# Differential attention in two halves of the heads, set among the q k v and w_o products

### What is the reference?

```
qkv = rms_norm(x) @ w_qkv                        # 1024 x 3072: q, k, v
q, k = rms_norm(q, q_norm), rms_norm(k, k_norm)  # per 64 columns
q, k = rope(first 16 of each 64 columns)
for head h, softmax parts c = 0, 1:
    p[c] = softmax(q[h, c] @ k[h, c].T / 8, causal)
o[h] = (p[0] - lam * p[1]) @ v[h]                # 256 x 128
o = rms_norm(o, subln) * (1 - lambda_init)       # per 128 columns
x = x + o @ w_o                                  # 1024 x 1024
```

### What does the change do?

q k v chunks are made in the order q, k, v of the first four heads, then of the last four. The attention steps of the first four heads run between quarter-chunks ("units", 12 matmuls) of the second three chunks, and four of the eight units of w_o run among the steps of the last four heads. VectorE scales keys only, by their inverse norms; the inverse norms of the queries and the 1/8 go into the scale of the exponential, the gains into the eviction of the transposes, the rotation takes only 16 of 64 columns with gains folded in. The mask is added in PSUM, and the exponential reads PSUM. Inverse roots come from GpSimd. The two parts of the scores have a PSUM bank each. The squares of o are summed while it is evicted. The w_ada tiles: 20 in the feed-forward, 4 in the q k v products.

```diff
-QKV_PAIRS = [(IN_BIG + 18432, IN_BIG + 20480), (IN_BIG + 22528, IN_BIG + 14336)]
+QKV_PAIRS = [(IN_BIG + 16384, IN_BIG + 18432), (IN_BIG + 20480, IN_BIG + 22528)]
+QKV_ORDER = [0, 2, 4, 1, 3, 5]
+QKV_UNITS = [(c, j, m) for c in QKV_ORDER[3:] for j in range(2) for m in range(2)]
+W_O_UNITS = [(c, 0, m) for c in range(2) for m in range(2)]
...
+    def chunk(c, m):
+        add(("qkv", c, m), "av"[m], {0: 4, 4: 6}.get(c, 0) + m)
+
+    def scores(i):
+        for c in range(2):
+            add(("diff", "scores", i, c), "e", 2 + 2 * (i % 2) + c)
+
+    def step(i, end, first=0):
+        if i + 2 < end:
+            scores(i + 2)
+        if i < end:
+            add(("diff", "weightsT", i), "a", 6)
+        if i > first:
+            add(("diff", "values", i - 1), "a", 7)
+
+    for c in QKV_ORDER[:3]:
         for m in range(TT):
-            add(("qkv", c, m), "av"[m])
-    add(("mod", 2), "v")
-    for u in range(8):
-        add(("qkT", u), "av"[u % 2])
-    attention_fills(plan, "diff", 16)
+            chunk(c, m)
+    add(("mod", 2), "v", 4)
+    for u in range(4):
+        add(("qkT", u), "av"[u % 2], 2 + u)
+    scores(0)
+    scores(1)
+    for i in range(9):
+        c, j, m = QKV_UNITS[i + 2]
+        if j:
+            chunk(c, m)
+        step(i, 8)
+    chunk(*QKV_UNITS[11][::2])
+    for u in range(4, 8):
+        add(("qkT", u), "av"[u % 2], u - 2)
+    scores(8)
+    scores(9)
+    for i in range(8, 17):
+        if i == 10:
+            for u in range(2):
+                add(("oT", u), "v", u)
+        step(i, 16, 8)
...
-                    b = fill(pe, (tag, "scores", i))
-                    first = mm(b[:, 0:w], lhs(g, 0, m), rhs(g, 0, w), start=True, stop=True)
...
+            def unit(name, j, m, signal_half=True):
+
+                if j == 0:
+                    open_banks[name, m] = fill(pe, name + (m,))
+                b = open_banks[name, m]
+                high, low = split_half(pe, name + (j,))
+                t = slice(m * P, (m + 1) * P)
+                for k in range(4):
+                    x = 4 * j + k
+                    signal = (filled if j else first_half_used if m else None) if k == 3 else None
+                    three_passes(b, XTH[:, x, t], high[:, k, :], XTL[:, x, t], low[:, k, :], x == 0, x == KD - 1, signal)
...
+            def scores(i):
+
+                h, m = DIFF_STEPS[i]
+                w = (m + 1) * P
+                qk = QKT[h // 4]
+                b = [fill(pe, ("diff", "scores", i, c)) for c in range(2)]
+                for c in range(2):
+                    r = slice(64 * c, 64 * c + 64)
+                    mm(b[c][:, 0:w], qk[r, h % 4, m * P:(m + 1) * P], qk[r, 4 + h % 4, 0:w],
+                       start=True, stop=True).then_inc(filled, 1)
...
+            def step(i, end, first=0):
+
+                if i + 2 < end:
+                    scores(i + 2)
+                if i < end:
+                    weights_transposed(i)
+                if i > first:
+                    values(i - 1)
...
+            qkv_unit(0)
             modulation(2)
-            pe.wait_ge(qk_ready, 1)
-            pe.wait_ge(diff_ready, 1)
-            to_channels(("qkT",), 8, lambda u: [(P, (2 * j + m) * P, QKVB[:, m, (2 * u + j) * P:(2 * u + j + 1) * P])
-                                                for j in range(2) for m in range(TT)])
-            wait_taken(pe, ("qkT", 6))
-            wait_taken(pe, ("qkT", 7))
-            attention("diff", DIFF_STEPS, 0, weights,
-                      lambda h, c, m: QKT[64 * c:64 * c + 64, h, m * P:(m + 1) * P],
-                      lambda h, c, w: QKT[64 * c:64 * c + 64, 8 + h, 0:w],
-                      lambda b, c, k: AT[:, b, k * P:(k + 1) * P], PT,
-                      lambda h, c, k: QKVB[:, k, 2048 + h * P:2048 + (h + 1) * P], P)
+            heads_to_channels(0)
+            qkv_unit(1)
+            scores(0)
+            scores(1)
+            for i in range(9):
+                qkv_unit(i + 2)
+                step(i, 8)
+            qkv_unit(11)
+            heads_to_channels(1)
+            scores(8)
+            scores(9)
+            for i in range(8, 17):
+                if i == 10:
+                    o_to_channels((0, 1))
+                if i in (11, 12, 15, 16):
+                    if i == 11:
+                        wait_taken(pe, ("oT", 1))
+                    c, j, m = W_O_UNITS[(11, 12, 15, 16).index(i)]
+                    unit(("w_o", c), j, m)
+                step(i, 16, 8)
+            wait_taken(pe, ("mod", 2))
             mod_gate(0)
-            pe.wait_ge(o_ready, 1)
-            to_channels(("oT",), 4, lambda u: [(P, (2 * j + m) * P, OA[:, m, (2 * u + j) * P:(2 * u + j + 1) * P])
-                                               for j in range(2) for m in range(TT)])
-            by_token(("w_o", 0), ("w_o", 0), BANK, transposed(("oT",)))
-            by_token(("w_o", 1), ("w_o", 1), BANK, lambda j: columns_after(j, "moe", ("w_o", 0, 1)))
+            o_to_channels((2, 3))
+            wait_taken(pe, ("oT", 3))
+            unit(("w_o", 0), 1, 0)
+            unit(("w_o", 0), 1, 1)
+            unit(("w_o", 1), 1, 0)
+            wait_taken(pe, ("w_o", 0, 1))
+            x_columns("moe", 0)
+            unit(("w_o", 1), 1, 1)
...
-                    if 1 < c < last_c:
-                        ada(1)
+                    ada(1)
...
+            def scaled(hf):
+
+                v.wait_ge(diff_roots, hf + 1)
+                keys = QKVB[:, :, D + hf * BANK:D + (hf + 1) * BANK].rearrange("p m (g w) -> p m g w", w=64)
+                roots = v3(s_qk[:, 32 * hf + 16:32 * hf + 32], TT)
+                V(tt_(keys, keys, bc(roots, 3, [P, TT, 8, 64]), MUL))
+                for q in range(2):
+                    x = QKVB[:, :, q * D + hf * BANK:q * D + (hf + 1) * BANK].rearrange("p m (g w) -> p m g w", w=64)
+                    x1, x2 = x[:, :, :, 0:8], x[:, :, :, 8:16]
+                    t = [ROT[:, i, q] for i in range(4)]
+                    for i, a in enumerate((x1, x2, x2, x1)):
+                        V(tt_(t[i], a, bc(ROPE[:, q, :, i, :], 2, [P, TT, 8, 8]), MUL))
+                    V(tt_(x1, t[0], t[1], SUB))
+                    V(tt_(x2, t[2], t[3], ADD), diff_ready if q else None)
...
+            def masked(i):
+
+                h, m = DIFF_STEPS[i]
+                w = (m + 1) * P
+                take(v, ("diff", "scores", i, 1))
+                at0 = (2 + 2 * m) * BANK
+                x = bank[:, at0:at0 + 2 * BANK].rearrange("p (c k) -> p c k", c=2)[:, :, 0:w]
+                if i >= 2:
+                    v.wait_ge(exps, i - 1)
+                V(tt_(x[:, :, w - P:w], x[:, :, w - P:w], bc(cst("future")[:, P:], 1, [P, 2, P]), ADD))
+                V(d.tensor_reduce(s_nm[:, i % 2, :], x, AX, ALU.max, negate=True))
+                at1 = 32 * (h // 4) + 8 * m + 2 * (h % 4)
+                V(tt_(s_nm[:, i % 2, :], s_nm[:, i % 2, :], s_qk[:, at1:at1 + 2], MUL), maxima)
+
+            def weighted(i):
+
+                m = DIFF_STEPS[i][1]
+                w = (m + 1) * P
+                v.wait_ge(exps, i + 1)
+                V(d.reciprocal(s_rcb[:, i % 2, :], s_sm[:, i % 2, :]))
+                V(tt_(s_rcb[:, i % 2, 1:2], s_rcb[:, i % 2, 1:2], s_lam[:, 2:3], MUL))
+                if i >= 2:
+                    v.wait_ge(filled, PLAN.filled(("diff", "weightsT", i - 2)))
+                a = AT[:, i % 2, 0:w]
+                V(ts(a, EE[:, i % 2, 0, 0:w], s_rcb[:, i % 2, 0:1], None, MUL))
+                V(stt(a, EE[:, i % 2, 1, 0:w], s_rcb[:, i % 2, 1:2], a, MUL, ADD), weights)
...
+            def o_norm(hf):
+
+                v.wait_ge(o_roots, hf + 1)
+                a = v3(s_mean, TT)[:, :, 4 * hf:4 * hf + 4]
+                o = OA[:, :, hf * BANK:(hf + 1) * BANK].rearrange("p m (g w) -> p m g w", w=P)
+                V(tt_(o, o, bc(a, 3, [P, TT, 4, P]), MUL), o_scaled)
...
+            for i in range(9):
+                if i < 8:
+                    weighted(i)
+                if i + 1 < 8:
+                    masked(i + 1)
+                c, j, m = QKV_UNITS[i + 2]
+                if (j, m) == (1, 1):
+                    qkv_out(c)
+                if i % 2 == 0 and i < 6:
+                    low_to(tile(9 + i // 2))
+                if i == 3:
+                    sums(1, 0)
+                elif i == 6:
+                    sums(1, 1)
+                elif i == 7:
+                    scaled(1)
...
+            o_sums_of(0)
+            heads_out(1)
+            masked(8)
+            for i in range(8, 16):
+                weighted(i)
+                if i + 1 < 16:
+                    masked(i + 1)
+                if i == 8:
+                    o_norm(0)
+                elif i == 9:
+                    low_to(tile(14))
+                elif i == 10:
+                    x_out(("oT",), lambda i: s_subg, units=(0, 1))
+                elif i == 11:
+                    low_to(tile(15))
+            o_sums_of(1)
```

(208 more changed lines are left out.)

225 lines of the change are left out of this document (137 added, 88 removed).

### What does the profiler show before the change?

One profiled execution on the slowest core, in us unless ns is written; L12 is line 12 of the kernel. 1 busy time (PEld: TensorE's weight loads), 2 busy tenths in 40 slices (PEclk: granted clock), 3 DMA queues, 4 the chain that ended last, 5 costly groups with the idle time before them and its releaser, 6 DMA issues. The chain is left out here.

```text
span 2159.8 us, 25533 instructions
## 1 busy us (share of the span) xinstructions
PE 1952.9 (90%) x9324; PEld 1632.3 (76%) x9324; DVE 1575.0 (73%) x1447; ACT 1177.9 (55%) x1235; POOL 108.8 (5%) x107
## 2 busy tenths in 40 slices
PE   8759978999958799999999999999999989778967
PEld 7648867888745678888888888888888878567656
DVE  6687355787876479989888898988888975546544
ACT  5411214443435457767767667667766754565363
POOL 1000000010130000000000000000000000300040
PEclk9868659999975789999999999999999999679968
DMA  7300005887720279999999999999999944104410
GB/s 260 103 1 1 30 20 183 284 310 266 277 101 1 108 270 376 336 373 350 366 343 365 372 339 375 335 378 344 364 349 358 380 139 170 59 20 149 141 40 20
DMA packets 161947, 489.00 MB, mean 226 GB/s; under 512 B 8178, under 2 KB 13427, under 8 KB 161745
## 3 DMA queue, kind: packets, MB, share of 16 engines
q1 hardware_dynamic: 153536, 458.21, 58.2%
q0 software_dynamic: 8336, 29.81, 3.9%
HBM read 485.36 MB, written 2.62 MB: 226 GB/s over the span
## 5 line engine op out<-in xcount | busy, mean ns | idle before, releaser
L2135 DVE TENSOR_TENSOR expert_weights_low<-BIG,expert_weights_high 128x2048 fp32r<-128x2048 f32 x336 | 750.4, 2286 | 57.0 <-ACT expert_weights_high L2607 56.9
L2607 ACT ACTIVATE expert_weights_high<-BIG 128x2048 fp32r<-128x2048 f32 x336 | 625.6, 1922 | 66.8 <-DMA BIG<-in_o_moe_up 37.8
L1091 PE MATMUL bank<-expert_weights_high,expert_x_high 128*128 128x512 f32 x896 | 352.2, 393 | 2.4 <-DVE expert_x_low L2200 2.3
L1093 PE MATMUL bank<-expert_weights_low,expert_x_high 128*128 128x512 f32 x896 | 349.6, 390 | 0.0
L1092 PE MATMUL bank<-expert_weights_high,expert_x_low 128*128 128x512 f32 x896 | 349.6, 390 | 0.0
L1656 DVE TENSOR_TENSOR weights_at<-BIG,weights_at 128x2048 fp32r<-128x2048 f32 (+2 forms) x100 | 219.6, 2196 | 136.5 <-ACT weights_at L2380 135.2
L2380 ACT ACTIVATE weights_at<-BIG 128x2048 fp32r<-128x2048 f32 (+2 forms) x100 | 183.6, 1836 | 219.2 <-PE bank L1093 48.6
L1091 PE MATMUL bank<-weights_at,x_high 128*128 128x512 f32 (+2 forms) x608 | 239.4, 394 | 12.1 <-DVE weights_at L1656 4.3
L1092 PE MATMUL bank<-weights_at,x_low 128*128 128x512 f32 (+2 forms) x608 | 236.9, 390 | 0.0
L1093 PE MATMUL bank<-weights_at,x_high 128*128 128x512 f32 (+2 forms) x608 | 236.5, 389 | 0.0
L1091 PEld LDWEIGHTS bank<-expert_weights_high,expert_x_high 128*128 128x128 f32 x896 | 168.6, 188 | 36.9 <-DVE expert_x_low L2200 2.4
(11 more groups left out here) (381 smaller groups left out, 2554.1 us busy)
## 6 DMA issues: line engine op xcount, KB each, us to landing
BIG<-in_o_moe_gate SPq DMA_DIRECT2D x112, 1024.0 KB, 5.2
BIG<-in_o_moe_up SPq DMA_DIRECT2D x112, 1024.0 KB, 5.6
BIG<-in_o_moe_down SPq DMA_DIRECT2D x112, 1024.0 KB, 5.3
BIG<-in_w_ada POOLq DMA_DIRECT2D x48, 512.0 KB, 4.9
BIG<-in_w_in SPq DMA_DIRECT2D x20, 1024.0 KB, 5.1
BIG<-in_o_w_qkv SPq DMA_DIRECT2D x12, 1024.0 KB, 7.0
BIG<-in_e_w_in SPq DMA_DIRECT2D x10, 1024.0 KB, 5.6
BIG<-in_e_ffn_gate SPq DMA_DIRECT2D x10, 1024.0 KB, 5.1
```

The source lines that it names most:

```text
L1091: mm(b, high_l, high_r, start=start, stop=False, skip_group_check=not check)
L1093: last = mm(b, high_l, low_r, start=False, stop=stop, skip_group_check=not check)
L2135: tt_(E_WL[q % E_SLOTS], half(q % E_SLOTS), E_WH[q % E_SLOTS].bitcast(F32), SUB).then_inc(w_low, 1)
L2607: f(E_WH[q % E_SLOTS], half(q % E_SLOTS), ACT.Copy).then_inc(w_high, 1)
```

### What were the times without the change?

| what | before |
|---|---|
| time, median of 3 | 2159.37 us (2158.85 to 2165.82) |
| the profiled execution, its span | 2161.59 us, 2159.8 us |
| PE / PEld busy in the span | 1952.9 / 1632.3 us |
| DVE / ACT / POOL busy in the span | 1575.0 / 1177.9 / 108.8 us |
| DMA | 489.00 MB, mean 226 GB/s |
| one high part of a weight half, ACT L2380 | 1.9 us |
| last matmul of the q k v products starts | 613.61 us |
| VectorE's last step of scaling and rotating ends | 640.97 us |

### What was expected?

No engine is full; a chain across engines sets the time. Stage terms sum to 163 us against some 197, 34 less; about 3 us given back leaves 31 less: 2128 us, range 2108 to 2144.

### What happened to the run time?

New time over old: 0.9962, so close to no change.

| what | before | after |
|---|---|---|
| time, median | 2160.09 us (9 runs, 2158.24 to 2165.82) | 2152.72 us (9 runs, 2148.30 to 2156.19) |
| ratio | 1 | 0.9962, 95% interval 0.995 to 0.9973 |
| span of the profiled execution | 2159.8 us | 2150.3 us |
| PE / DVE / ACT busy in the span | 1952.9 / 1575.0 / 1177.9 us | 1919.5 / 1565.6 / 1180.2 us |

What follows compares the result with a forecast made beforehand.

Steps and rivals of the forecast that it cites:

- the sum for the stage after the change: From the first q k v product through w_o: all terms together 163 us, 34 us less than before.
- the wait for the first rotated heads with its transposes: After three chunks, one unit and the modulation: a wait and transposes, 6 us.
- the first four heads' steps among products: First half, attention steps between q k v units, with first scores ahead and the last unit behind: 53 us.
- the last four heads' eight steps: Second half: eight steps with w_o units and the norm among them, 34 us.
- the last four units of w_o: End of the stage, behind the tail: four units of w_o products, 11 us.
- the 23.10 us wait: After the q k v products before the change: TensorE stands 23.10 us while q and k are normed and rotated.
- The sum for the stage before: Kernel before, first q k v matmul to last of w_o: some 197 us.
- Three chunks, one unit and the modulation: Start of the changed stage: 42 us, in which VectorE can scale the first half.
- the tail behind the last step: Between the second half's eight steps and the last four units: 9 us.
- nine rounds: First half: a unit and a step each round, engines waiting in program order; 5 us a round, 46 in all.
- start-up of the second: Between the halves: the last unit, transposes and start-up of the second half, together 11 us.
- The feed-forward: Four more w_ada tiles there, together with low clock among the second half's sparse matmuls, cost about 3 us.

### Why was the prediction wrong?

**The step that failed** is the sum for the stage after the change, from the first q k v product to the router: it was put at 163 us and took 190.6. Four of its terms were too small: the wait for the first rotated heads with its transposes (6 us, measured 15.6), the first four heads' steps among products (53, measured 57.7), the last four heads' eight steps (34, measured 42.6) and the last four units of w_o (11, measured 14.6; a unit is 12 products of 512 columns). The kernel was forecast 31 us faster and became about 8 us faster.

**What held.** That no engine bounds the stage and a chain across engines does, that the 23.10 us wait would go, and the direction. The sum for the stage before was 197 us against 201.4 measured. Three chunks, one unit and the modulation were put at 42 us and took 42.3 (549.43 to 591.77); the tail behind the last step at 9 and took 8.3.

**The main cause: new waits between engines, made by the order of their lists, took back most of what was forecast; the largest that one edit gives back is VectorE's low part in the first half.** The prediction put the attention steps and the products side by side and allowed 46 us for nine rounds "as the engines wait on one another". With a unit and the first scores ahead and the last unit behind, the first half was put at 53 us and took 57.7 (607.39 to 665.1). In three of its rounds VectorE stood up to 4.3 us for ScalarE's high part of a weight half, and for the last 2.2 to 2.9 us of each such wait the exponentials that it could have weighted were ready; TensorE, in its own order, stood 5.5, 1.9 and 5.0 us. With only VectorE's low part moved one round later the kernel took 2141.57 us, a ratio of 0.9912 against 0.9962, the stage 181.4 us and the first half 48.4 (602.41 to 650.8), less than the 53 forecast: the place of three low parts was worth more than the whole change had brought. The Trainium skill, page "PSUM — Partial Sum Buffer", section "Engine vs sequencer instructions", says that ScalarE's, VectorE's and GpSimd's queues are strict FIFO and that matmuls keep program order; the trace agrees, as VectorE's weighting stood 5.2 us behind a low part although its input was there.

**The wait for the first heads was mis-sized, and it is the largest gap of one term, 9.6 us.** Wait and transposes were put at 6 us and took 15.6 (591.77 to 607.39), 4.6 of them for the transposes and their eviction, so that the wait itself, 10.98 us, had been put at under 2. It has two parts of about the same size. GpSimd's power of 32 columns takes 7.56 us, 5.42 of which VectorE stands; the kernel before had powers of 2 columns only, of 0.69 to 1.75 us. Behind it VectorE's scaling and rotation take 5.1 us, which the prediction had beside the products. With a square root on ScalarE and a reciprocal on VectorE in place of the power TensorE's wait fell from 10.98 to 5.55 us and the stage by 3.3 us, the time by 1.7 us, inside the uncertainty.

**The second half was mis-sized by 8.6 us.** Its eight steps were put at 34 us with the w_o units among them and took 42.6. With no product and no transpose of o among them they took 36.8 us, 4.6 us a step, where a step before the change took 3.5. Part of that is the step itself: in the run with all q k v products ahead of the first half's steps, a pair of steps alone takes 7.7 us against 6.7 before. There exponentials, weighting, mask and maximum follow one another, and ScalarE waits 1.2 to 1.4 us and VectorE 1.3 to 1.5 us in each step; the change had turned the order of mask and weighting around. That this order is the reason is not shown. With the old order put back the kernel took 2142.53 us (ratio 0.991), but its trace shows only 4.8 us in the stage, and the second half 41.7 us. What sets the second half's pace is therefore open. What the traces show there is the wait of TensorE for the first part of o: 5.75 us in the changed kernel, 4.01 with the mask first, and products that start at half speed behind it.

**The clock follows the waits.** Behind that wait TensorE's products of 512 columns start 0.43 us apart, in the dense stretch of w_o 0.234 us (twelve in 2.80 us before the change), and the granted clock of 680 to 700 us is 0.54, close to the lower of its two levels, 1.2 of 2.4 GHz. The Trainium skill, page "TensorE: Matmul & The Clock Gate", section "Wait — 56ns, not 53.3ns?", has 426.7 ns from start to start at the low level for 512 columns, which the trace agrees with, and 215.7 ns at the high level, where this trace has 234 and the measurement decides. In the first half the clock is mostly an effect: when only the low part was moved, the granted clock of 600 to 640 us went from 0.84 to 0.95, and of the 9.3 us that the first half lost, 7.3 were TensorE's waits and 2.0 its busy time. In the second half the two were not told apart.

**The last four units of w_o** were put at 11 us and took 14.6 with the columns for the next norm. The same holds before the change: w_o was put at about 23 us and took 26.2 (720.73 to 746.97). The sum for the stage before was 4.4 us short, so this term costs the forecast time, but hardly the forecast gain.

**What interleaving is worth.** With all q k v units ahead of the steps the kernel took 11.2 us more (stage +9.6), with w_o in one piece 3.2 us more (stage +2.3). So products of 31 and 11 us at full clock, woven in, bring about 10 and 3 us against these two orders; the first is an upper bound, as in that run TensorE also stood 9.21 us for the first exponentials, 5.4 of them because VectorE still had the second half's scaling, an eviction and a low part to do. The forecast had 6 us in the first half (eleven units 30.8 and eight steps 28 put at 53) and 5 us in the second (28 and 11.2 put at 34). The worth of weaving was therefore not what failed; it was reckoned on steps as fast as before, and on next to no wait for the first heads.

**The feed-forward** was charged with some of 3 us for four more w_ada tiles. The stage begins at 546.4 us on average in the seven traces with the change (544.1 to 549.4) and at 545.60 before it: about 1 us, less than its spread.

**Does that account for the missing gain?** The stage was forecast 27.6 us too short: wait and transposes 9.6, first half 4.7, start-up of the second 1.4, its steps 8.6, last units 3.6, tail -0.7, together 27.2. With low part, mask order and root mended the kernel took 2135.68 us and the stage 172.1: 18.5 us of it are back, and the stage is 9.1 us longer than forecast. The second half's steps are 7.3 us over (41.3 against 34), wait and transposes 5.8 (11.8 against 6) and the last units 3.5, while the first half is 5.8 us under its 53.

### What carries over to other kernels?

When independent work is woven into a chain that goes to and fro between engines, check each insertion on each engine's list: a piece that waits for another engine must stand where its input has long been ready, or all that is ready behind it stands too. Price the woven stage by that order, not by busy times: here 42 us of products among the steps saved at most some 13 us. And compare the order inside the old loop with the new one, since a swap of two neighbouring pieces (mask and weighting) may put the engines of an overlapped step one behind the other.

### What was not expected of the hardware?

GpSimd's power of a 128 x 32 tile took 5.43 and 7.56 us, of 128 x 8 1.64 to 1.66 us; VectorE's reciprocal of 128 x 32 took 0.35 us and ScalarE's square root 0.23 us behind a table load of 1.28 us. The unit of twelve products behind the first transposes took 2.95 us in some traces and 4.9 in others, at granted clocks of 1.00 and 0.55, and the length of the wait ahead does not tell which: 10.98 us came before a fast one, 5.55 and 11.82 us before slow ones. And with identical work ahead of it the stage began anywhere from 544.1 to 549.4 us: single executions of these kernels differ by as much as half of what was to be measured, so medians and the length of the stage had to be read together.
